# Triangular inverse of a delta-rule layer: five doubling levels on compact 32x32 blocks, values' taps in PSUM, residual and refined inverse summed by TensorE

**Trace summary.** How to read it: one execution, slowest core, us unless ns; L and a number is a source line. 1 busy time by engine, 2 the same in 40 slices (tenths; PEclk the granted TensorE clock), 3 DMA queues, 4 the chain that set the end, 5 groups by cost and what they waited for, 6 DMA issues and landing times.

```text
span 470.1 us, 7893 instructions; the slowest of 8 cores (465.9 to 470.1 us)
## 1 busy us (share of the span) xinstructions
PE 457.7 (97%) x2949; PEld 341.8 (73%) x2949; DVE 295.6 (63%) x597; ACT 256.0 (54%) x651; POOL 143.9 (31%) x139
## 2 busy tenths in 40 slices
PE   7999999999999999999999999999999999999996
PEld 7574754788888888888888888888897675333432
DVE  1855585178959987895998789599768743100000
ACT  3845338834784686478468547846956652021111
POOL 1523128144531843453184345318200200000000
PEclk9999999999999999999999999999999999999999
DMA  7968999992311111121111111010409959999980
GB/s 178 357 219 251 347 283 298 330 333 84 114 46 46 45 46 47 45 91 46 45 47 46 45 46 46 0 45 1 180 2 289 326 209 302 332 344 348 346 300 22
DMA packets 10485, 76.72 MB, mean 163 GB/s; under 512 B 1168, under 2 KB 1616, under 8 KB 6992
## 3 DMA queue, kind: packets, MB, share of 16 engines
q1 hardware_dynamic: 10368, 76.18, 48.8%
q10 hardware_dynamic: 80, 0.03, 0.0%
HBM read 75.92 MB, written 0.29 MB: 162 GB/s over the span
## 4 chain that ended last, share of the span: by engine, by line
PE 87%; DMA 6%; DVE 4%; issue 1%; ACT 1%; SPq 1%; DVEq 0%; ACTq 0%
PE bank L708 26%; PE bank L970 9%; PE bank L1111 8%; PE bank L959 8%; DMA big<-in_wide_tiles 4%; PE bank L1132 4%; PE bank L767 3%; PE bank L997 3%; PE bank L884 2%; PE bank L891 2%; DMA xt<-in_x_tiles 2%; PE bank L863 2%; PE bank L752 2%; PE bank L723 2%; PE bank L779 2%; PE bank L983 2%
## 5 line engine op out<-in xcount | busy, mean ns | idle before, releaser
L1323 ACT CAST yr<-bank 128x512 fp32r<-128x512 f32 (+1 forms) x192 | 89.6, 519 | 80.6 <-PE bank L970 80.4
L708 PE MATMUL bank<-h_hi,wlo 128*128 128x512 f32 x192 | 86.3, 449 | 3.4 <-DVE wlo L1437 1.9
L1660 DVE TENSOR_TENSOR pmat<-bank,cst 128x512 fp32r<-128x512 f32 (+1 forms) x112 | 71.8, 643 | 16.4 <-PE bank L970 13.1
L669 POOL CAST whi<-wraw 128x512 fp32r<-128x512 f32 x47 | 37.3, 795 | 130.7 <-PE bank L708 89.4
L708 PE MATMUL bank<-h_hi,whi 128*128 128x512 f32 x192 | 75.7, 394 | 0.0
L708 PE MATMUL bank<-h_lo,whi 128*128 128x512 f32 x192 | 75.2, 392 | 0.0
L959 PEld LDWEIGHTS bank<-pmat,yr 128*128 128x128 f32 x384 | 54.1, 190 | 24.5 <-DVE pmat L1660 12.2
L671 POOL TENSOR_TENSOR wlo<-wraw,whi 128x512 fp32r<-128x512 f32 x47 | 64.0, 1362 | 3.8
L970 PE MATMUL bank<-yr,pmat 128*128 128x256 f32 (+1 forms) x384 | 63.6, 288 | 0.0
L959 PE MATMUL bank<-pmat,yr 128*128 128x128 f32 x384 | 57.3, 271 | 0.7 <-DVE pmat L1660 0.3
L1482 DVE SCALAR_TENSOR_TENSOR va<-raw,cols,va 128x512 f32<-128x512 f32 x48 | 54.4, 1134 | 0.0
(11 more groups left out here) (227 smaller groups left out, 735.0 us busy)
## 6 DMA issues: line engine op xcount, KB each, us to landing
big<-in_wide_tiles SPq DMA_DIRECT2D x6, 2048.0 KB, 18.2
wraw<-in_kv_tiles SPq DMA_DIRECT2D x23, 512.0 KB, 3.3
late<-in_ffn_tiles SPq DMA_DIRECT2D x5, 2048.0 KB, 15.5
big<-in_out_tiles SPq DMA_DIRECT2D x4, 2048.0 KB, 16.2
big<-in_ffn_tiles SPq DMA_DIRECT2D x4, 2048.0 KB, 16.6
late<-in_down_tiles SPq DMA_DIRECT2D x3, 2048.0 KB, 20.6
dcmat<-decay_rows SPq DMA_DIRECT2D x8, 512.0 KB, 3.6
last<-in_ffn_tiles SPq DMA_DIRECT2D x2, 2048.0 KB, 18.5
```

What stands on the lines that cost most here:

```text
L669: nc.gpsimd.tensor_copy(whi[slot][:, :, :], src).then_inc(hi_ready, 1)
L708: mm = nc.tensor.matmul(bank[stream_bank(st)][:, :], w[m % RING][:, k % HALF, :], r[:, k, :], start=(k == 0 and j == 0), stop=(k == KD - 1 ...
L1323: op = nc.scalar.copy(yr[:, a, 2 * hf:2 * hf + 2, lo_half:hi_half, :], pair[:, :, lo_half:hi_half, :])
L1660: nc.vector.tensor_tensor(pmat[:, a, :, 0:cut], b4[a][:, :, 0:cut], over_tiles(LEVEL0 + i)[:, :, 0:cut], ALU.mult).then_inc(pm_done, 1)
```

**Timings so far.**

| what | value |
|---|---|
| time, median of 3 (lowest to highest) | 470.94 us (469.49 to 474.12) |
| profiled execution: its own time / span of its slowest core | 471.93 us / 470.1 us |
| ScalarE busy | 256.0 us (54%) |
| GpSimd busy | 143.9 us (31%) |
| mean granted TensorE clock, cores | 0.997 to 1.000 |
| chain that ended last, by engine | PE 87%, DMA 6%, DVE 4%, ACT 1% |
| longest wait of TensorE for another engine | 1.9 us |

**Computes.**

```python
L = jnp.where(strict, jnp.einsum('bnhid,bnhjd->bnhij', k_beta, kc) * decay, 0.0)
sol = lax.linalg.triangular_solve(L + eye, rhs, left_side=True, lower=True, unit_diagonal=True)
...
qkv = jax.nn.silu(causal_depthwise_conv(qkv, conv_w))        # 4 taps
x = x + gdn_mixer(rmsnorm(x))                                 # 16 heads of 128
x = x + swiglu(rmsnorm(x));  out = rmsnorm(x)                 # 1024 -> 2816 -> 1024
```

**Patch.** The first five levels work on the 32x32 diagonal blocks held compactly, 32 columns wide (`small_pair`, `acomp`): VectorE transposes the blocks, 32x32 each, from PSUM to PSUM (`turn_small`) and spreads them over 128 columns under the level's mask (`spread`); the matmul that kept the transpose (P product) is gone in these levels. Level six widens to the full matrix, level seven joins halves. So there are 16 half steps. The first transposes of `amat` on TensorE are gone. Identity matmuls of 512 columns start the accumulation of residual and refined inverse, so that ScalarE only copies both (VectorE computed them before). The first tap of values and keys goes to ScalarE; the sums of the values' taps lie in PSUM. `unit_plus_n` goes from VectorE to GpSimd, most of `vn` from ScalarE to VectorE, the first state copy from VectorE to ScalarE.

```diff
-LEVELS = (1, 2, 3, 4, 5, 6, 7)
+BLOCK = 32
+LEVELS = (1, 2, 3, 4, 5, 6)
+SMALL = 5
-HALVES = 2 * NL
+HALVES = 2 * SMALL + 6
+WIDEN, JOIN, LAST = 2 * SMALL, 2 * SMALL + 2, 2 * SMALL + 4
-FILL = dict(zip(ORDER, [1] * 14 + [2, 0, 2, 3, 99]))
+FILL = dict(zip(ORDER, [1] * 16 + [2, 0, 2, 2, 99]))
# TensorE
-                    if i < NL - 1:
-                        for t in range(NT):
-                            mm = nc.tensor.matmul(b4[a][:, t, :], yr[:, a, t, 1, :], pmat[:, a, t, :],
-                                                  start=True, stop=True)
-                        mm.then_inc(p_done, 1)
...
+                def small_level(n):
...
+                    first, end = (BLOCK if lv == 0 else 0), (BLOCK if lv == SMALL - 1 else 2 * BLOCK)
                     for t in range(NT):
+                        mm = nc.tensor.matmul(bank[2 + a][:, t * 2 * BLOCK + first:t * 2 * BLOCK + end], pmat[:, a, t, :],
+                                              yr[:, a, t, 0, first:end], start=True, stop=True)
                     mm.then_inc(yr_done, 1)
+                def widen(n):
...
+                    for t in range(NT):
+                        mm = nc.tensor.matmul(b4[a][:, t, :], yr[:, a, t, 1, :], pmat[:, a, t, :], start=True, stop=True)
...
+                    for t in range(NT):
+                        mm = nc.tensor.matmul(half_tiles(4 + a)[:, t, :], pmat[:, a, t, :], yr[:, a, t, 1, HB:P], start=True, stop=True)
+                def join(n):
...
+                    for t in range(NT):
+                        mm = nc.tensor.matmul(half_tiles(a)[:, t, :], yr[:, a, t, 1, :], pmat[:, a, t, 0:HB], start=True, stop=True)
...
+                    for t in range(NT):
+                        mm = nc.tensor.matmul(b4[2 + a][:, t, :], pmat[:, a, t, :], yr[:, a, t, 0, :], start=True, stop=True)
...
+                    nc.tensor.matmul(b4[2 + a][:, :, :], ident_r[:, :], ident_r[:, :].unsqueeze(1).to_broadcast([P, NT, P]),
+                                     start=True, stop=False)
                     for t in range(NT):
                         mm = nc.tensor.matmul(b4[2 + a][:, t, :], amat[:, a, t, :], xmat[:, a, t, :],
-                                              start=True, stop=True)
+                                              start=False, stop=(t == NT - 1))
...
+                        nc.tensor.matmul(b4[YF_BANK[a]][:, :, :], ident_r[:, :], yr[:, a, :, 0, :], start=True, stop=False)
+                        pe.wait_ge(f_done, g * 2 + a + 1)
# ScalarE
+            def small_blocks(g):
+                act.wait_ge(a_chain, g * 2 + 2)
+                for r in range(BLOCKS):
+                    rows = slice(r * BLOCK, (r + 1) * BLOCK)
+                    nc.scalar.copy(acomp[rows, :, :, :].rearrange("p a t j -> p (a t) j"),
+                                   amat[rows, :, :, rows].rearrange("p a t j -> p (a t) j")).then_inc(acomp_done, 1)
...
+                for a in range(2):
+                    act.wait_ge(res_done, g * 2 + a + 1)
+                    nc.scalar.copy(fmat[:, a, :, :], b4[2 + a][:, :, :]).then_inc(f_done, 1)
# VectorE
+                def turn_small(n):
...
+                        dve.wait_ge(yr_done, g * HALVES + n - 1)
+                        source = small_pair(a)[:, :, 0 if n >= WIDEN else 1, :]
+                    nc.vector.transpose(turned_small(a), source).then_inc(small_turned, 1)
...
                 for n in range(HALVES):
...
+                    if n < JOIN:
+                        dve.wait_ge(small_turned, g * TURNS_SMALL + n + 1)
+                        spread(pmat[:, a, :, :], a, turned_small(a), LEVEL0 + n // 2 if n < WIDEN else DIAG).then_inc(pm_done, 1)
+                        if n >= WIDEN:
+                            spread(yr[:, a, :, 0, :], a, small_pair(a)[:, :, 0, :], DIAG)
...
+                    if n + 1 < JOIN:
+                        turn_small(n + 1)
                     beside_level(n)
...
-                for a in range(2):
-                    dve.wait_ge(res_done, g * 2 + a + 1)
-                    nc.vector.scalar_tensor_tensor(out=fmat[:, a, :, :], in0=b4[2 + a][:, :, :], scalar=-1.0, in1=over_tiles(IDENT),
-                                                   op0=ALU.mult, op1=ALU.add).then_inc(f_done, 1)
```

More of the change, by code:

```diff
@@ L53 @@
 SLOTS = 4
-LEVELS = (1, 2, 3, 4, 5, 6, 7)
-NL = len(LEVELS)
-IDENT, INCL, UNSEEN, PAIR = range(4)
+BLOCK = 32
+BLOCKS = P // BLOCK
+LEVELS = (1, 2, 3, 4, 5, 6)
+SMALL = 5
+IDENT, INCL, UNSEEN, DIAG = range(4)
 LEVEL0 = 4
+EYE_SMALL, PAIR_SMALL = range(2)
 GATE_COLS = 2 * HEADS
-NCONST = LEVEL0 + NL
+NCONST = LEVEL0 + len(LEVELS)
 FIRST_TABLES = INCL + 1
@@ L70 @@
 DOWN_UNITS = [(k, min(HALF, KF - k)) for k in range(0, KF, HALF)]
-HALVES = 2 * NL
+HALVES = 2 * SMALL + 6
+WIDEN, JOIN, LAST = 2 * SMALL, 2 * SMALL + 2, 2 * SMALL + 4
+PRODUCTS = LAST
+TURNS_SMALL = JOIN
+COPIED = [n for n in range(HALVES) if not WIDEN - 2 <= n < WIDEN]
+COPIES = len(COPIED)
 HB = P // 2
 ORDER = [f"half{n}" for n in range(HALVES)] + [f"window{n}" for n in range(5)]
-FILL_FIRST = dict(zip(ORDER, [3, 3] + [2] * 12 + [2, 2, 2, 4, 99]))
-FILL = dict(zip(ORDER, [1] * 14 + [2, 0, 2, 3, 99]))
-FILL_LAST = dict(zip(ORDER, [1, 0] * NL + [0, 0, 1, 0, 0]))
+FILL_FIRST = dict(zip(ORDER, [3, 3] + [2] * 14 + [2, 2, 2, 2, 99]))
+FILL = dict(zip(ORDER, [1] * 16 + [2, 0, 2, 2, 99]))
+FILL_LAST = dict(zip(ORDER, [1, 0] * 7 + [0, 0] + [0, 0, 1, 0, 0]))
 CHAIN_HEADS = ((1, 1), (0, 1), (0, 1))
@@ L141 @@
 TAP_HALVES = (3, 4, 5, 6, 8, 9)
+KEY_TAPS = 10
+FULL_COPY = 3
 SILU_HALF = 9
@@ L342, in build, with small_pair, turned_small, half_tiles @@
         head_seen = [b[:, 0:P] for b in (bank[0], bank[1])]
-        def last_level(a):
-            return bank[2 + 2 * a][0:HB, 0:NT * HB].rearrange("p (t i) -> p t i", i=HB)
+        def small_pair(a):
+            return bank[2 + a][:, 0:NT * 2 * BLOCK].rearrange("p (t k j) -> p t k j", k=2, j=BLOCK)
+        def turned_small(a):
+            return bank[a][:, 0:NT * BLOCK].rearrange("p (t j) -> p t j", j=BLOCK)
+        def half_tiles(b, rows=P):
+            return bank[b][0:rows, 0:NT * HB].rearrange("p (t i) -> p t i", i=HB)
+        def copies(g, n):
+            return g * COPIES + COPIED.index(n) + 1
         def evacuated(engine, st):
@@ L448, in build @@
         ar_done = sem("ar_done")
+        acomp_done = sem("acomp_done")
+        small_unit = sem("small_unit")
+        small_turned = sem("small_turned")
+        join_made = sem("join_made")
+        vfirst_done = sem("vfirst_done")
+        kfirst_done = sem("kfirst_done")
+        ident_made = sem("ident_made")
         x_copied = sem("x_copied")
@@ L929, in fill @@
                         issued[0] += 1
-                for a in range(2):
-                    pe.wait_ge(a_done, g * 2 + a + 1)
-                    if g > 0:
-                        pe.wait_ge(vn_done, g * 2 - 1 + a)
-                    for t in range(NT):
-                        mm = nc.tensor.transpose(b4[a][:, t, :], amat[:, a, t, :], ident)
-                    mm.then_inc(p_done, 1)
[L940 to L945, removed]
+                def small_level(n):
+                    lv, a = n // 2, n % 2
+                    pe.wait_ge(pm_done, g * PRODUCTS + n + 1)
+                    if lv == 0:
                         if g > 0:
@@ new lines, in last_level @@
+                def last_level(n):
+                    a = n % 2
+                    pe.wait_ge(join_made, g * 2 + a + 1)
+                    pe.wait_ge(yr_copied, copies(g, n - 2))
+                    for t in range(NT):
+                        mm = nc.tensor.matmul(half_tiles(4 + a, HB)[:, t, :], pmat[:, a, t, 0:HB], yr[:, a, t, 0, HB:P],
+                                              start=True, stop=True)
+                    mm.then_inc(yr_done, 1)
+                for n in range(HALVES):
+                    fill(f"half{n}")
+                    (small_level if n < WIDEN else widen if n < JOIN else join if n < LAST else last_level)(n)
@@ L1141, in _ @@
             pe.wait_ge(same_made, 1)
-            pe.wait_ge(x1sq_done, 1)
-            nc.tensor.matmul(bank[3][:, 0:1], same_token[:, :], small[:, 0:1], start=True, stop=True).then_inc(x1ss_done, 1)
+            pe.wait_ge(token_squared, 1)
+            nc.tensor.matmul(bank[3][:, 0:1], same_token[:, :], small[:, 0:1], start=True, stop=True).then_inc(token_summed, 1)
             for c in range(1, n_chunks):
@@ L1150, in _ @@
                 down(i)
-            pe.wait_ge(x2sq_done, 1)
-            nc.tensor.matmul(bank[3][:, 1:2], same_token[:, :], small[:, 2:3], start=True, stop=True).then_inc(x2ss_done, 1)
+            pe.wait_ge(token_squared, 2)
+            nc.tensor.matmul(bank[3][:, 1:2], same_token[:, :], small[:, 2:3], start=True, stop=True).then_inc(token_summed, 1)
         @block.scalar
@@ L1268, in _ @@
             key_length(0)
+            small_blocks(0)
             for c in range(2):
@@ L1313, in delta_rule @@
                 for n in range(HALVES):
```

(98 more changed lines are left out.)

202 lines of the change are left out of this document (101 added, 101 removed).

**Effect.** The kernel now needs 17.7% more time.

The changed kernel takes 554.13 us at the median against 472.53 us for the kernel before, measured beside it: a ratio of 1.177, 95% interval 1.167 to 1.186. It is slower by some 82 us.

What follows compares the result with a forecast made beforehand. TensorE was taken as the bound: 4.0 us less work a group, 32 us over eight, less about 1 us a group of hold-ups and part of the last group's gain, left about 22 us: 449 us, range 430 to 463.

Steps and rivals of the forecast that it cites:

- TensorE bounds the kernel, so its work per group counts: Whole kernel: TensorE busy for 97% of the span against 63% for VectorE, a group's window coming every 41.2 us.
- TensorE's work falls by 4.0 us a group: TensorE, each group: 16.1 us removed; 5.8, 4.7 and 1.6 us added; net 4.0 us less, 32 us over eight groups.
- VectorE's load stays about even, near 34 us a group: VectorE, each group: added turns and passes about offset removed work, near 34 us against TensorE's 37.
- TensorE is held up by about 1 us a group: TensorE, each group: turn and spread in one in-order queue hold it up here and there, about 1 us subtracted.
- The way to the other side: Twelve small steps a group: TensorE waits 0.45 us in each, 5.4 us against 4.0 gained, 482 us; slower given 0.08.
- A part of the last group's gain is waited away: Last group and behind it: feed-forward weights keep DMA at nine tenths, so part of the gain is lost; no separate size.

**Why the prediction was wrong.**

The forecast was 449 us, faster by 22; measured were 554 us, slower by 82. The cause is that the change moved the path from product to product, and from one group to the next, into the in-order queues of VectorE and ScalarE, so that TensorE, which had waited for 0.1 us of a 41.1 us group, waits for 7.1 us of a 51.2 us one, and that its longer waits are followed by stretches at half its clock. (A group has two parts: its levels, from the first product to the first transpose of the inverse, and from there the turn to the next group's first product.) Undoing the two worst orders at the turn (GpSimd's addition of the identity later, ScalarE's squares of the keys earlier) and holding the clock with matmuls of no use brought the kernel from 554 to 513 us, half of the loss; holding the clock alone brought 26 us, the late addition alone 18, the early squares alone 10 to 13. The other half was placed, in stretches of the trace, but not taken back.

- **TensorE bounds the kernel, so its work per group counts.** Right for the kernel before, and it stopped being true with the change. That step was used as if it held for both.
- **TensorE's work falls by 4.0 us a group.** Right in its sign, and high. Starts in the timeline give what busy time over count blurs. The pair of products of an old step, before the change, and a small step of the changed kernel, each with the hop behind it:

```profile
199.41 0.56 PE L959 MATMUL bank<-pmat,yr 128*128 128x128 f32 x4
199.80 0.69 PE L970 MATMUL bank<-yr,pmat 128*128 128x256 f32 x4
200.33 0.59 PE L863 MATMUL bank<-state,kf 128*128 128x256 f32 x2
```

```profile
229.04 0.53 PE L983 MATMUL bank<-yr,pmat 128*128 128x64 f32 x4
229.40 0.68 PE L901 MATMUL bank<-state,kf 128*128 128x256 f32 x2
```

  The pair took 0.92 us (0.149 and 0.172 us a product were assumed, 1.28 in all) and the small step 0.36 (0.145 a product, 0.58, was assumed, near the length of a weight load). Ten small steps and four of about 0.9 stand where twelve pairs stood: 11.0 - 3.6 - 3.6 = 3.8 us less; the first transposes go (0.95) and four identity matmuls come (0.32 each): 3.5 us less a group at most, as small steps further on in the same trace took 0.46 to 0.52. Busy time says less: with the clock held and the turn repaired a middle group had 42.8 us of it, 3.1 for 26 extra matmuls at 0.12, and the rest is 39.7 against 41.0 before. So TensorE's load fell by 1.3 to 3.5 us a group, and that was worth nothing.
- **VectorE's load stays about even, near 34 us a group.** Right: 24.3 us in the levels before and after, 10.2 and 9.2 at the turn. Load was the wrong thing to compare. The busy share does not tell that VectorE stood idle for 8.3 us and then had nine microseconds of passes in a row that the next group waited for.
- **TensorE is held up by about 1 us a group: this is the step that failed.** It was held up by 7.1 us, and the sum had no term for the clock at all. In a middle group, with mean granted clocks of 0.87 and 0.96, 2 x 0.13 x 35.1 + 2 x 0.04 x 16.1 = 10.4 us ran at half speed, which costs at most half of that, as some of it was waiting. The sum with both is 41.1 + 7.1 + 5.2 less the 3.5 to 1.3 of the step above, 49.9 to 52.1 us, against 51.2 measured. The two do not add up when one is taken away, since a slow TensorE also gives VectorE time: holding the clock gained 3.4 us a group, and shortening the two middle taps of VectorE's convolutions gained nothing while the clock could fall (557.6 us; the cores' mean clock fell from 0.910 to 0.886) and 5 us with it held. The Trainium skill says of this, in "TensorE: Matmul & The Clock Gate", section "HAM oscillation — how this bites in real kernels", that gaps in a kernel's matmuls can send the clock down and up again and again; the trace agrees, with means of 0.87 to 0.92 in the levels of groups 3 to 6 and 0.68 in the last group's, and 0.98 to 1.00 on every core once matmuls stood ahead of the waits.
- **The way to the other side was each small step's passage through VectorE, 0.45 us of waiting in each, 482 us.** The place was half right. The waits were few and long: 1.27 and 2.56 us at the turn, 1.10 at the fifth small step, 1.72 at the first joining product, and the forecast gave the whole side a chance of 0.08.
- **A part of the last group's gain is waited away, behind the transfers of the weights.** There was no gain to lose: at full clock, in the run with the late addition, its levels took 27.3 us against 24.8, and in the changed kernel 31.1 to 38.7 us, at mean clocks of 0.61 to 0.84.
- **What made the turn long.** Two orders that no count of work shows. ScalarE's squares of the keys had come behind its copies of the residual, which wait for TensorE; put first, the turn from one group to the next fell from 16.1 to 14.4 us. And the identity's addition, moved from VectorE to GpSimd, ran while VectorE's passes `qhat` and `yr` were due: 1.25 and 1.35 us instead of 0.28 each; held back, the turn fell to 14.0. "SBUF — State Buffer" of the Trainium skill, section "Who interferes with whom", has it that a VectorE instruction with two inputs in SBUF contends with a GpSimd one that reads SBUF, and that the later one waits; the two passes have two inputs in SBUF, and the trace agrees.
- **What is left open.** At full clock and with the turn repaired the kernel still took 513 us against 475. On the slowest cores the 40 us between the two traces lie nearly all in the levels of the six middle groups (21 us), in group 0's (49.1 us against 37.9) and in the last group's (32.0 against 24.8). Part of this is the price of holding the clock: the last group's levels, with 88 extra matmuls in them, took 4.7 us more than the 27.3 they took at full clock without any, and one middle group's took 30.9 with 22 extra and 30.4 without, against 28.2 before. What makes the levels 2.2 to 2.5 us longer at full clock without extras was not tried; shortening VectorE's taps took 1.4 us off them. Nor was a kernel with the compact blocks alone, without the other moves. Group 0 stays open too: four more items of fill fell into its levels (34 instead of 30), TensorE waited 3.0 us there for a weight load by DMA on the slowest core, and with the clock held and the turn repaired it took 41.2 to 49.6 us, core by core. Its DMA engines were busy for 0.91 of the stretch or more before and after, so a limit by the transfers is a rival that nothing here rules out.

**What to carry to other kernels.**

Where one engine is at 97% and hides everything else, taking work from it pays only as long as the others can keep it fed. Lay the new path from product to product out as a queue of instructions per engine, in order, with the semaphore that each one waits for, and above all at the turn between two units of work; a sum of busy times can stay even while TensorE's waits grow by 7 us a group. And give TensorE's waits a second price: in this kernel waits of 1.7 to 2.6 us were mostly followed by 3 to 5 us at half its speed, so matmuls of no use put ahead of a wait can shorten a kernel; in the last group, with 88 of them, they cost more than they gave on five of eight cores.

**What the runs showed of the hardware that was not expected.**

- TensorE's granted clock, 1.00 in every group before, fell to means of 0.87 to 0.92 in the levels of groups 3 to 6. Counted on all eight cores of the changed kernel between 200 and 400 us, of the waits that began at the full level all 32 of 2.5 to 2.6 us were followed by the low level, 16 of 24 of 1.7 us, and none of 24 of 1.1 us; with the clock held by extra matmuls, none of 40 waits of 1.3 us was. In the last group, which has few matmuls in each step, it stayed at the low level for 20 us in one piece in the changed kernel (427 to 447 us, granted clock 0.50), and for the whole 41.4 us on the slowest cores of the runs with short taps and with the early squares; with the late addition one core went through it at 1.00.
- Four products with 64 columns came 0.36 us apart from the next instruction, and four with 32 columns as well (with the clock held: 213.30 to 213.66 us): at 32 columns nothing more was gained, at 0.09 us a product, although the records give the 128-column weight load 0.14 us.
- VectorE's tap of the values with the running sum in PSUM took 0.728 us on average, and 1.134 us with it in SBUF in the kernel before; the keys' taps, in SBUF in both kernels, took 0.945 and 0.965. GpSimd's work beside them was not held fixed. A 32x32 transpose of 128 columns from PSUM to PSUM took 0.322 us.
